# A pre-scaled moving operand and 512-column matmuls in all expansions, and a gate product moved from GpSimd to VectorE

## The edit

`WIDE` and `SCALED` say for each expansion from which chunk on it is wide, and from which on it multiplies with a moving operand that already holds `gain * x / rms`. VectorE makes the operand's eight tiles (`scale_dve`), ScalarE their high parts and VectorE the low ones; the operand lies in the scratch, and in the mixer in a free part of `h_split`. A scaled wide chunk's result is the sum of its two PSUM halves and gets no multiplication by `1/rms`. ScalarE copies the right halves out for the wide chunks (`copy_right`). In the two conv expansions, VectorE in place of GpSimd multiplies the two halves of the gate (`hidden`) and makes the low parts (`lo`).

```diff
-NARROW = 5
-WIDE = ("upA", "upB")
+WIDE = {"up0": 7, "up1": 7, "upA": 5, "upB": 6, "pool_in": 3, "cv": 0, "gates": 0}
+SCALED = {"up0": 7, "up1": 7, "upA": 7, "upB": 7, "pool_in": 3, "cv": 0, "gates": 0}
...
-        self.wide = phase in WIDE and n >= NARROW
+        self.wide = phase in WIDE and n >= WIDE[phase]
+        self.scaled = phase in SCALED and n >= SCALED[phase]
...
 def take_scaled(dve, c, dst, tiles=2):
             if c.wide:
-                dve.wait_ge(up_right, wide_count(c))
-                dve.tensor_tensor(dst, ps[:, c.bank:c.bank + 2, 0:T], S(ACC + 2 * c.slot, 2),
+                dve.wait_ge(up_right, WIDE_COUNT[c.number])
+                dve.tensor_tensor(dst, ps[:, c.bank:c.bank + 2, 0:T], right_halves(c),
                                   ALU.add).then_inc(pair_taken, 2)
+                if c.scaled:
+                    return
                 dve.wait_ge(*taken(c.last))
                 dve.tensor_tensor(dst, dst, rinv[:, :].unsqueeze(1).to_broadcast([P, 2, T]),
                                   ALU.mult).then_inc(up_scaled, 1)
...
+        def copy_right(act, c):
+            act.activation(right_halves(c), ps[:, c.bank:c.bank + 2, T:2 * T], ACT.Copy).then_inc(up_right, 1)
...
+        def scale_dve(dve, tr, phase, gain, ks):
+            for k in ks:
+                dve.scalar_tensor_tensor(out=scaled_words(phase)[:, k, 1, :], in0=x[:, k, :],
+                                         scalar=gain[:, k:k + 1], in1=rinv[:, :],
+                                         op0=ALU.mult, op1=ALU.mult).then_inc(*tr["xn"].one())
+        def scaled_hi(act, tr, phase, gs, l):
+            for g in gs:
+                act.wait_ge(*tr["xn"].count(2 * g + 2, l))
+                act.activation(scaled_operand(phase)[:, 2 * g:2 * g + 2, 0, :],
+                               scaled_words(phase)[:, 2 * g:2 * g + 2, 1, :], ACT.Copy)\
+                   .then_inc(*tr["xhi"].one())
+        def scaled_lo(dve, tr, phase, gs, l):
+            for g in gs:
+                dve.wait_ge(*tr["xhi"].count(g + 1, l))
+                both = scaled_operand(phase)[:, 2 * g:2 * g + 2, :, :]
+                dve.tensor_tensor(both[:, :, 1, :], scaled_words(phase)[:, 2 * g:2 * g + 2, 1, :],
+                                  both[:, :, 0, :].bitcast(F32), ALU.subtract).then_inc(*tr["xlo"].one())
...
+            if c.scaled:
+                multiply_wide(pe, c, (c.bank, c.bank + 1), scaled_operand(c.phase), 0, KT, True, True,
+                              lambda k: tr["xlo"].count(k // 2 + 1, c.layer), hooks=hooks)
...
 up_dve (VectorE):
                     taps(c, 0)
+                    if at == 2:
+                        hidden(c, 2)
+                    lo(c, 2)
+                    hidden(c, 1)
...
-                    if at == 3 and post is not None:
-                        unroot_dve(dve, *post)
+                if phase in SCALED and at in (2, 3):
+                    scale_dve(dve, pre, phase, gain, range(0, 4) if at == 2 else range(4, 8))
+                if phase in SCALED and at in (4, 5):
+                    scaled_lo(dve, pre, phase, (0, 1) if at == 4 else (2, 3), l)
+                if at == 5 and post is not None:
+                    unroot_dve(dve, *post)
...
-        def up_pool(pool, phase, n, tr, l):
...
 hybrid_dve (VectorE), in the first stage of the mixer:
+                if g == 2:
+                    scale_dve(dve, N["normM"], "pool_in", gains2("mpre", l), range(KT))
                 if g == 3:
+                    scaled_lo(dve, N["normM"], "pool_in", G4, l)
                     unroot_dve(dve, PN["postA"], l)
```

More of the change, by code:

```diff
@@ L39, with events @@
 LEVELS = 8
-NARROW = 5
 AWAKE = 6
 MEAN_AT = 4
-WIDE = ("upA", "upB")
-FIRST = [("ev_in", 13, 13), ("ev_out", 4, 4), ("up0", FF1, FF1), ("down0", 12, 7),
+WIDE = {"up0": 7, "up1": 7, "upA": 5, "upB": 6, "pool_in": 3, "cv": 0, "gates": 0}
+SCALED = {"up0": 7, "up1": 7, "upA": 7, "upB": 7, "pool_in": 3, "cv": 0, "gates": 0}
+def events(name, count):
+    return name, count, count + max(0, count - WIDE[name]) if name in WIDE else count
+FIRST = [("ev_in", 13, 13), ("ev_out", 4, 4), events("up0", FF1), ("down0", 12, 7),
          ("od_xr", 4, 4), ("od_gate0", 1, 1), ("od_ax", 2, 0), ("od_gate", 3, 3), ("od_out", 4, 4),
[L48 to L51, removed]
+         events("up1", FF1), ("down1", 12, 7)]
+LAYER = [events("upA", FF2), ("downA", 12, 7), ("bg", 4, 4), events("pool_in", 4), events("cv", 8),
+         events("gates", 8), ("conv_out", 4, 4), ("pool", 1, 4), ("pool_out", 4, 4),
+         ("w_o", 4, 4), events("upB", FF2), ("downB", 12, 7)]
 C0, E0 = {}, {}
@@ L98 @@
 EV_GK, EV_Q = 2, 3
-PRE, ACC, GEL, HID, HB = 0, 8, 16, 20, 24
+PRE, ACC, GEL, HID, HB, XN = 0, 8, 16, 20, 24, 24
+HYBRID = ("bg", "pool_in", "cv", "gates")
+SCALED_NORMS = ["ffnnorm0", "ffnnorm1", "normA", "normM", "normB"]
 YA, PIN, GA, GP, PRE2, ACC2, UU, INV = 0, 8, 16, 24, 32, 38, 41, 44
@@ L157, in __init__ @@
         self.slot = self.number % RING
-        self.wide = phase in WIDE and n >= NARROW
-        self.event = E0[phase] + n + layer * LAYER_EVENTS + (n - NARROW if self.wide else 0)
+        self.wide = phase in WIDE and n >= WIDE[phase]
+        self.scaled = phase in SCALED and n >= SCALED[phase]
+        self.event = E0[phase] + n + layer * LAYER_EVENTS + (n - WIDE[phase] if self.wide else 0)
         self.bank = self.event % BANKS
+        assert not self.wide or self.bank % 2 == 0, phase
         self.last = self.event + 1 if self.wide else self.event
@@ L167, in chunks @@
     return [Chunk(phase, n, layer) for n in range(done, count)]
+WIDE_COUNT, UNSCALED_COUNT = {}, {}
+_w, _u = 0, 0
+for _layer, _stages in [(0, FIRST)] + [(_l, LAYER) for _l in range(LAYERS2)]:
+    for _name, _nc, _ in _stages:
+        for _n in range(_nc):
+            _chunk = Chunk(_name, _n, _layer)
+            _w += _chunk.wide
+            _u += _chunk.wide and not _chunk.scaled
+            WIDE_COUNT[_chunk.number], UNSCALED_COUNT[_chunk.number] = _w, _u
 def program(nc, x_in, stream, par1_in, par2_in, ev_const, mask_const, mats, inv_in, out):
@@ L185, in program @@
         hs = sb("h_split", [P, FF1, 2, T], F32R)
+        with nc.sbuf_tensor("scratch_first", [P, XN, T], F32), \
+                nc.sbuf_tensor("scaled_split", [P, KT, 2, T], F32R) as xn_up:
+            pass
         scr = sb("scratch", [P, SCR, T])
@@ L227, in program @@
         halved = sem("post_gains_halved")
+        xn_made = sem("scaled_operand_made")
+        xn_hi_ready = sem("scaled_operand_hi_ready")
+        xn_lo_ready = sem("scaled_operand_lo_ready")
         def round_chunk(act, n):
@@ L331, in take_scaled, with right_halves, scaled_operand, scaled_words @@
                               ALU.mult).then_inc(pair_taken, 1)
+        def right_halves(c):
+            return S({"pool_in": GP, "cv": GP, "gates": PIN}.get(c.phase, ACC) + 2 * c.slot, 2)
+        def copy_right(act, c):
+            act.activation(right_halves(c), ps[:, c.bank:c.bank + 2, T:2 * T], ACT.Copy).then_inc(up_right, 1)
+        def scaled_operand(phase):
+            return hs[:, 16:24, :, :] if phase in HYBRID else xn_up[:, :, :, :]
+        def scaled_words(phase):
+            at = H(16, 2 * KT) if phase in HYBRID else S(XN, 2 * KT)
+            return at.rearrange("p (k a) t -> p k a t", a=2)
+        def scale_dve(dve, tr, phase, gain, ks):
[15 more added lines that the diff above has]
+                                  both[:, :, 0, :].bitcast(F32), ALU.subtract).then_inc(*tr["xlo"].one())
         def taken(event):
@@ L342, in pre_tracks @@
                         total=sqacc[:, 1 if layered else 0, :], eps=eps_squared if layered else eps,
-                        hi=Signal(sem(name + "_hi_ready"), n), lo=Signal(sem(name + "_lo_ready"), n))
+                        hi=Signal(sem(name + "_hi_ready"), n), lo=Signal(sem(name + "_lo_ready"), n),
+                        **{k: Signal(sem_, 3 * m, SCALED_NORMS.index(name) * m) for k, sem_, m in
+                           (("xn", xn_made, KT), ("xhi", xn_hi_ready, 4), ("xlo", xn_lo_ready, 4))
+                           if name in SCALED_NORMS})
         PRE_STEPS = ["mean", "rms", "inverse"]
@@ L439, in pre_pe, with whole_pe @@
                     pe.wait_ge(lo_ready, c.number + 1)
-                    whole(pe, c, hooks={mean_at: lambda: mean_pe(pe, tr, summed, l), 2: mean})
+                    whole(pe, c, tr, hooks={mean_at: lambda: mean_pe(pe, tr, summed, l), 2: mean})
                     done = 3
-                whole_pe(pe, ph, n, l, done)
-        def whole_pe(pe, ph, n, l, done=0):
+                whole_pe(pe, ph, n, tr, l, done)
+        def whole_pe(pe, ph, n, tr, l, done=0):
             for c in chunks(ph, n, l, done):
@@ L447, in whole_pe, with whole @@
                 pe.wait_ge(lo_ready, c.number + 1)
-                whole(pe, c)
-        def whole(pe, c, hooks={}):
-            if c.wide:
+                whole(pe, c, tr)
+        def whole(pe, c, tr, hooks={}):
```

(51 more changed lines are left out.)

## The program it belongs to

```python
def rms_norm(x, g):
    return x * lax.rsqrt(jnp.mean(x * x, axis=-1, keepdims=True) + 1e-6) * g

def conv_ffn(x, w_up, conv_w, conv_b, w_down):        # first stack: up0/down0, up1/down1
    h = causal_dwconv(x @ w_up, conv_w, conv_b)        # 1024 -> 6144, 3 taps
    u, g = jnp.split(h, 2, axis=-1)
    return (u * jax.nn.gelu(g)) @ w_down

def swiglu(h, w_gate_up, w_down):                      # second stack: upA/downA, upB/downB
    g, u = jnp.split(h @ w_gate_up, 2, axis=-1)        # 1024 -> 5632
    return (jax.nn.silu(g) * u) @ w_down

def hybrid_mixer(h, w_in, b_gate, conv_w, w_conv_out, w_pg, b_pg, pool_scale, w_pool_out, w_o):
    z = h @ w_in                                       # 1024 -> 6144
    b_g, c_g, v, p, gates = jnp.split(z, [1024, 2048, 3072, 4096], axis=-1)
    y_a = (b_g * causal_depthwise_conv(c_g * v, conv_w)) @ w_conv_out
    y_p = pool_mixer(p, w_pg, b_pg, pool_scale) @ w_pool_out
    g_a, g_p = jnp.split(jax.nn.sigmoid(gates + b_gate), 2, axis=-1)
    return (g_a * y_a + g_p * y_p) @ w_o
# second stack, per layer: x += 0.5*norm(swiglu(norm(x)));  x += norm(hybrid_mixer(norm(x)));
#                          x += 0.5*norm(swiglu(norm(x)))
```

## The kernel as it stood

| | before |
|---|---|
| median of 3 runs | 1861.85 us (1861.85 to 1862.13) |
| profiled execution, its own time | 1861.95 us |
| span of the trace | 1860.1 us |
| TensorE busy | 1822.5 us (98%), 13284 matmuls |
| VectorE busy | 1436.2 us (77%), 1707 instructions |
| ScalarE busy | 972.5 us (52%), 1174 instructions |
| GpSimd busy | 204.1 us (11%), 160 instructions |
| HBM read | 331.65 MB, 179 GB/s |

### One profiled run, no edit

The page is one execution under the profiler, slowest core; times in us unless marked ns, Lnnn a source line. Parts: engine busy times, 40 slices in busy tenths (PEclk is TensorE's granted clock), DMA queues, the critical chain, the costliest instruction groups (busy, mean ns, idle before and its releaser), DMA issues.

```text
span 1860.1 us, 31793 instructions
## 1 busy us (share of the span) xinstructions
PE 1822.5 (98%) x13284; PEld 1720.6 (92%) x13284; DVE 1436.2 (77%) x1707; ACT 972.5 (52%) x1174; POOL 204.1 (11%) x160
## 2 busy tenths in 40 slices
PE   7999999999999999999999999999999999999997
PEld 7889999999999998899999998889888999999887
DVE  7987996598998578758875797759775896578774
ACT  6356665385765455544453555545553445445542
POOL 2001321000432030002200010001000320001000
PEclk9999999999999999999999999999999999999999
DMA  7324555434555545564454455554555445445551
GB/s 291 131 105 159 184 183 201 182 137 181 182 204 181 204 159 183 204 221 146 164 199 175 159 188 197 192 193 167 196 204 204 159 174 191 157 161 205 199 207 67
DMA packets 46789, 334.67 MB, mean 180 GB/s; under 512 B 5184, under 2 KB 5568, under 8 KB 6464
## 3 DMA queue, kind: packets, MB, share of 16 engines
q1 hardware_dynamic: 46512, 332.20, 49.3%
q0 software_dynamic: 144, 0.52, 0.1%
HBM read 331.65 MB, written 1.05 MB: 179 GB/s over the span
## 4 chain that ended last, share of the span: by engine, by line
PE 82%; DVE 10%; ACT 3%; POOL 2%; DMA 1%; issue 1%; SPq 0%; DVEq 0%; ACTq 0%
PE psum L277 24%; PE psum L282 12%; PE psum L261 11%; PE psum L263 11%; PE psum L262 11%; PE psum L303 6%; DVE w_lo L243 4%; PE psum L310 3%; POOL scratch L1748 1%; DMA w_raw<-stream_in 1%; POOL x_resid L393 1%; ACT w_hi L234 1%; POOL scratch L1745 1%; DVE scratch L330 1%; PE psum L599 1%
## 5 line engine op out<-in xcount | busy, mean ns | idle before, releaser
L234 ACT ACTIVATE w_hi<-w_raw 128x2048 fp32r<-128x2048 f32 x313 | 597.3, 1913 | 416.3 <-PE psum L263 157.6
L243 DVE TENSOR_TENSOR w_lo<-w_raw,w_hi 128x2048 fp32r<-128x2048 f32 x313 | 724.1, 2316 | 37.8 <-ACT w_hi L234 37.7
L261 PE MATMUL psum<-x_split,w_hi 128*128 128x256 f32 x1896 | 541.0, 285 | 13.9 <-DVE x_split L425 10.5
L262 PE MATMUL psum<-x_split,w_hi 128*128 128x256 f32 x1896 | 537.0, 283 | 0.0
L263 PE MATMUL psum<-x_split,w_lo 128*128 128x256 f32 x1896 | 537.0, 283 | 0.0
L261 PEld LDWEIGHTS psum<-x_split,w_hi 128*128 128x128 f32 x1896 | 364.4, 192 | 15.4 <-issue 14.8
L262 PEld LDWEIGHTS psum<-x_split,w_hi 128*128 128x128 f32 x1896 | 364.5, 192 | 0.5
L263 PEld LDWEIGHTS psum<-x_split,w_lo 128*128 128x128 f32 x1896 | 364.4, 192 | 0.0
L277 PE MATMUL psum<-x_split,w_hi 128*128 128x512 f32 x1088 | 341.7, 395 | 0.0
L277 PE MATMUL psum<-h_split,w_hi 128*128 128x512 f32 x816 | 256.3, 395 | 0.0
L282 PEld LDWEIGHTS psum<-x_split,w_lo 128*128 128x128 f32 x1088 | 204.4, 188 | 48.3
(11 more groups left out here) (249 smaller groups left out, 2412.3 us busy)
## 6 DMA issues: line engine op xcount, KB each, us to landing
w_raw<-stream_in SPq DMA_DIRECT2D x313, 1024.0 KB, 4.8
x_resid<-x_in SPq DMA_DIRECT2D x1, 1024.0 KB, 7.1
y_out<-x_resid SPq DMA_DIRECT2D x4, 256.0 KB, 2.5
scratch<-mask_in SPq DMA_DIRECT2D x1, 768.0 KB, 11.1
scratch<-ev_in SPq DMA_DIRECT2D x1, 512.0 KB, 9.7
scratch<-inv_in POOLq DMA_DIRECT2D x1, 512.0 KB, 6.6
params<-par_in SPq DMA_DIRECT2D x1, 247.0 KB, 7.3
matrices<-mat_in SPq DMA_DIRECT2D x1, 192.0 KB, 8.9
```

What stands on the lines that cost most here:

```text
L234: act.activation(w_hi[:, n % RING, :], raw[:, n % RAWS, :], ACT.Copy).then_inc(hi_ready, 1)
L243: dve.tensor_tensor(w_lo[:, n % RING, :], raw[:, n % RAWS, :], w_hi[:, n % RING, :].bitcast(F32), ALU.subtract).then_inc(lo_ready, 1)
L261: pe.matmul(dst, w_hi[:, c.slot, b:b + P], src[:, k0 + k, 0, :], start=opens, stop=False)
L262: pe.matmul(dst, w_hi[:, c.slot, b:b + P], src[:, k0 + k, 1, :], start=False, stop=False)
```

## A guess before measuring

TensorE was taken to bound the expansions, with VectorE nearly full. Of at most 34 us saved, 8 us stay in the conv expansions and 3 us in the mixer; upB loses 1 us: about 10 us gained, 1851 us, between 1838 and 1868.

## Measured

The edit cost 1.3% of the run time.

The kernel after took 1885.74 us (median, 1884.15 to 1888.35) against 1861.99 us before in the same session: ratio 1.0127, 95% interval 1.011 to 1.0145. It is 24 us slower. About 1851 us had been forecast, with a range from 1838 to 1868 us.

What follows compares the result with a forecast made beforehand.

Steps and rivals of the forecast that it cites:

- the price of a wide chunk: In the expansions: a wide chunk takes TensorE 5.23 us against 5.75 us narrow, saving 0.52 us, 34 us at most over 66.
- The stalls in the conv expansions: In each conv expansion the scaled operand's 5.3 us of VectorE work stalls TensorE 4 to 5 us; 8 us gained in all.
- only one chunk of lag: In the conv expansions: wide chunks leave VectorE one chunk of lag, part of the reason for stalls of 4 to 5 us.
- The taps: In the conv expansions: VectorE's four taps fall from 2.62 us to 1.8 us a chunk.
- the rival: Conv expansions: taps stay at 2.62 us, each expansion ends some 9 us later, time 1874 us; slower overall had chance 0.15.
- The mixer: In each mixer layer TensorE stalls by 5.3 us and some 2 us more, against 8.8 us saved; 3 us gained in all.
- the place ahead of the reciprocal: In the mixer: 5.3 us of operand work ahead of the reciprocal delays GpSimd's residual and pooling means, stalling TensorE by 5.3 us.

## Review

### Why the prediction was wrong

**Main cause of the outcome.** The change takes 1056 matmuls away and no columns, which is worth 12 us of TensorE's time (66 chunks at 0.187 us); and it adds VectorE work, an operand that has to be ready at a given chunk, and a second PSUM bank for each chunk at places where VectorE was late. The stalls that this makes, with the clock that falls in them, cost more than twice what the wide form saves. Of the 22.2 us by which the span grew, 14.5 us lie in the expansions of the two-layer mixer (140.35 us to 147.6 us a layer), 5.4 us in the two conv expansions, 2.6 us in the gate-and-up ones. With the mixer's expansions put back the kernel took 12.5 us less than the changed one (11.3 us over the old one), and with only the two conv expansions narrow again 4.8 us less.

**The failed step: the price of a wide chunk.** The forecast put the saving at 0.52 us a chunk, 34 us in all, and let stalls take two thirds of it. It divided a stretch of upB by its matmuls as if all were wide; 99 of the 520 were narrow. A stretch of wide chunks alone gives 5.55 us against 5.75 us for a narrow chunk. With 68 chunks of the old kernel turned from wide to narrow, where nothing waits for VectorE, each of them cost 0.187 us. At that price the 66 chunks are worth 12 us, less than the stalls that the forecast itself expected (2 x 4.6 + 2 x 7.3 = 24 us): with this one term right, its own sum would have been 12 us slower. Some 10 us more are stalls that were sized too small: 6 us in the mixer, 2.4 us in the conv expansions, 2.2 us in upA and upB.

The Trainium skill, "TensorE: Matmul & The Clock Gate", section "Wait — 56ns, not 53.3ns?", gives a fixed cost of about 2.5 ns for a matmul at full clock. By it, an estimate, 16 matmuls fewer save 0.04 us a chunk. The trace goes the same way but further: 0.187 us / 16 = 12 ns for each of these fp32r matmuls.

**The stalls in the conv expansions: about right in size, the reason in part.** 4 to 5 us a stage were forecast. TensorE waited 4.1 us in the first one, and at a granted clock of 0.91 over the 20 us around it lost another 20 x 0.09 = 1.8 us; 5.9 us less 17 x 0.18 = 3.1 us is the 2.7 us measured. That VectorE has no time to catch up before the switch was right: with the wide chunks begun four chunks later, the operand made at the same place, the stretch had no wait, the second of these stages was 3.7 us shorter, and the whole kernel took 9.3 us less than the changed one. That wide chunks leave only one chunk of lag is not what TensorE waited for here: in the middle of the first wide chunk, with both banks in hand, it waited 3.1 us for the last low parts of the pre-scaled operand.

**The taps: right.** They were estimated at 1.8 us without GpSimd beside them and took 1.66 us; the rival, that they stay at 2.62 us, fell. (By the forecast's own terms that rival comes to 1862 + 2 x 9 - 3 + 1 = 1878 us and not to the 1874 us that it gave.) With both conv expansions narrow and only the gate product and low parts moved to VectorE, up1 and down1 took 206.10 us, just as before. The Trainium skill, "SBUF — State Buffer", section "Who interferes with whom", says that a VectorE instruction with two SBUF inputs and a GpSimd instruction that reads SBUF contend for one port pair and exclude one another. This case's traces agree: the taps, with two SBUF inputs, took 2.62 us beside GpSimd and 1.66 us alone.

**The mixer: the cause was right, the sizes were short.** The pre-scaled operand was forecast to cost 5.3 us and the two banks some 2 us a layer, 7.3 us, against 8.8 us gained. With the operand not made, the mixer's expansions took 142.03 us in place of 147.59 us: it costs 5.6 us. The wide form without it cost 1.7 us net of its 3.1 us of saving, so the gross loss is 4.8 us. The trace gives 4.7 us of it: the stall is 4.2 us where 1.2 us had been, and the clock, 0.66 in the 5 us behind it, takes 5 x 0.34 = 1.7 us. The two-bank need and the clock together were thus 4.8 us and not 2 us. Adding up a layer: 5.6 + 4.8 - 3.1 = 7.3 us, measured 7.2 us.

**The path was not only the one that was named.** The forecast blamed the place ahead of the reciprocal that releases GpSimd's residual. With the operand's four subtractions behind it the residual began 2.4 us sooner, and the kernel took 1885.31 us, no less. Beside GpSimd they took 5.72 us in place of 2.50 us. In both places that were tried the work arrived at TensorE; a later place, in VectorE's idle time of 4.5 us before the pooling's low parts, was not tried.

**Left open.** The 2.6 us in upA and upB were not put back alone. In the changed kernel's upA of layer 1, TensorE waits 1.1 us while the gate product takes 1.51 us beside GpSimd's residual in place of 0.42 us; the reciprocal that releases this residual had been moved two chunks on, from narrow chunks to wide ones. With upB wide from its sixth chunk, as upA is, in place of its seventh, upB and downB took 0.7 us more and TensorE waited 1.1 us there too. That fits, and the place of the reciprocal itself is argued only. A kernel wide only in the mixer's gates was not tried either.

### What to carry to other kernels

Price a form of an instruction in a stretch that holds nothing else, and check the mix by the counts; fewer matmuls over the same columns save only a small fixed cost each. Before work is added to an engine that is nearly full, ask how far behind it is at that moment, when its result is needed, and how many buffers stand between it and the engine that sets the pace: in the mixer, a form that takes two banks of four turned a wait of 1.2 us into waits of 4.2 us. Put such a switch after the lag has been worked off: in the conv expansions, four chunks later took 9.3 us off.

### What the runs showed of the hardware

A wait of TensorE can cost more than its length. In the mixer of the changed kernel, TensorE waited 3.25 us; this is what came behind it:

```profile
915.35 0.73 PE L304 MATMUL psum<-h_split,w_hi 128*128 128x512 f32 x2 [3.25 <-DVE scratch L351]
915.92 0.39 PE L309 MATMUL psum<-h_split,w_lo 128*128 128x256 f32 x2
916.15 0.74 PE L304 MATMUL psum<-h_split,w_hi 128*128 128x512 f32 x2
916.69 0.63 PE L309 MATMUL psum<-h_split,w_lo 128*128 128x256 f32 x2
917.11 1.05 PE L304 MATMUL psum<-h_split,w_hi 128*128 128x512 f32 x2
```

The first pairs run at the old pace, then a narrow pair takes 0.63 us (0.39 us before) and the next wide pair 1.05 us: the clock has fallen from 2.4 to 1.2 GHz, 1.3 us after TensorE resumed. From 915 to 920 us the granted clock is 0.66, which costs 1.7 us on top of the wait. In up0, behind the wait of 3.14 us, the first wide pair already took 1.22 us. Behind the wait of 1.2 us in the mixer of the kernel before, the granted clock stayed at 1.00.

Four VectorE subtractions of 128x512 took 2.50 us alone and 5.72 us beside GpSimd's four multiplications. Those took 6.73 us then, 7.63 us in the kernel before and 9.66 us in the changed kernel; why they differ was not worked out. Moving the subtractions from a place without GpSimd to one beside it gained nothing here.
